# Pairing query heads over both partition halves in the attention of a two-layer block

**Trace summary.** How to read it: one execution, slowest core, us unless ns; L and a number is a source line. 1 busy time by engine, 2 the same in 40 slices (tenths; PEclk the granted TensorE clock), 3 DMA queues, 4 the chain that set the end, 5 groups by cost and what they waited for, 6 DMA issues and landing times.

```text
span 2660.5 us, 21275 instructions
## 1 busy us (share of the span) xinstructions
PE 2233.8 (84%) x8516; PEld 1070.4 (40%) x8516; DVE 757.7 (28%) x1738; ACT 365.0 (14%) x830; POOL 0.2 (0%) x4
## 2 busy tenths in 40 slices
PE   4978899996888898969799878888876978767997
PEld 2444544444433232325354432222222445336873
DVE  2154301124212221243421221111114558533001
ACT  1036410001100000001530110000000132201000
POOL 0000000000000000000000000000000000000000
PEclk8978799997898999989799889999997989778999
DMA  8103512211399999982364349999997101432341
GB/s 321 63 32 128 213 55 72 103 64 63 134 429 429 428 428 428 428 327 95 127 253 159 157 169 429 429 429 429 427 428 308 62 34 64 183 141 103 127 150 71
DMA packets 106261, 593.20 MB, mean 223 GB/s; under 512 B 8011, under 2 KB 11803, under 8 KB 81459
## 3 DMA queue, kind: packets, MB, share of 16 engines
q1 hardware_dynamic: 101907, 583.43, 54.3%
q10 hardware_dynamic: 4256, 8.41, 0.9%
HBM read 590.77 MB, written 1.05 MB: 222 GB/s over the span
## 4 chain that ended last, share of the span: by engine, by line
PE 70%; DMA 13%; DVE 12%; issue 3%; ACT 2%; ACTq 1%; DVEq 0%
PE bank L1355 22%; PE bank L1580 17%; DMA weight_ring<-in_w_up_e 9%; PE bank L624 6%; PE bank L1304 4%; DMA arena<-in_w_up_e 3%; PE bank L400 3%; PE bank L642 3%; PE bank L1607 3%; PE bank L1479 3%; PE bank L1321 3%; PE bank L1551 2%; PE bank L1568 2%; DVE arena L1891 1%; PE bank L1337 1%
## 5 line engine op out<-in xcount | busy, mean ns | idle before, releaser
L1355 PE MATMUL bank<-weight_ring,arena 128*128 128x512 f32 (+1 forms) x1408 | 599.9, 589 | 7.0 <-DVE small L1801 2.3
L1580 PE MATMUL bank<-weight_ring,arena 128*64 128x512 f32 (+1 forms) x1664 | 504.3, 652 | 114.4 <-DMA weight_ring<-in_w_up_e 90.7
L1355 PEld LDWEIGHTS bank<-weight_ring,arena 128*128 128x128 f32 x1408 | 269.6, 192 | 333.8 <-issue 324.3
L1580 PEld LDWEIGHTS bank<-weight_ring,arena 128*64 128x64 f32 (+1 forms) x1664 | 144.3, 134 | 381.9 <-issue 377.3
L1304 PE MATMUL bank<-const,arena 128*128 128x128 f32 (+3 forms) x818 | 135.6, 328 | 138.1 <-DVE arena L1753 62.6
L1580 PE MATMUL bank<-arena 128*64 128x512 f32 (+1 forms) x384 | 185.5, 640 | 19.1 <-DMA weight_ring<-in_w_up_e 14.6
L1304 PEld LDWEIGHTS bank<-const,arena 128*128 128x128 f32 (+3 forms) x818 | 119.7, 191 | 188.0 <-DVE arena L1753 66.0
L1607 PE MATMUL bank<-weight_ring,arena 128*64 128x512 f32 (+1 forms) x800 | 177.8, 593 | 0.4 <-DMA weight_ring<-in_w_down_e 0.4
L624 PE MATMUL bank<-arena,weight_ring 128*128 128x256 f32 x704 | 154.3, 383 | 1.0 <-DVE small L1801 1.0
L2333 ACT ACTIVATE arena<-bank 64x512 f32<-64x512 f32 (+1 forms) x64 | 37.7, 589 | 825.5 <-PE bank L1580 825.4
L624 PEld LDWEIGHTS bank<-arena,weight_ring 128*128 128x128 f32 x704 | 135.2, 192 | 20.1 <-DVE small L1801 1.4
(11 more groups left out here) (330 smaller groups left out, 1649.3 us busy)
## 6 DMA issues: line engine op xcount, KB each, us to landing
weight_ring<-in_w_gate_e SPq DMA_DIRECT2D x52, 2048.0 KB, 15.4
weight_ring<-in_w_up_e SPq DMA_DIRECT2D x52, 2048.0 KB, 12.3
weight_ring<-in_w_down_e SPq DMA_DIRECT2D x50, 2048.0 KB, 11.9
weight_ring<-in_w_ada SPq DMA_DIRECT2D x24, 2048.0 KB, 10.0
weight_ring<-in_w_in SPq DMA_DIRECT2D x23, 2048.0 KB, 8.2
arena<-in_w_down_e SPq DMA_DIRECT2D x14, 2048.0 KB, 14.2
arena<-in_w_gate_e SPq DMA_DIRECT2D x12, 2048.0 KB, 16.3
arena<-in_w_up_e SPq DMA_DIRECT2D x12, 2048.0 KB, 14.9
```

What stands on the lines that cost most here:

```text
L1355: mm = pe.matmul(b[:, 0:c1 - c0], lhs[:, k, t * P:t * P + P], slot_view(r)[:, k, c0:c1], start=(k == 0), stop=(k == ks - 1))
L1580: mm = pe.matmul(banks_[n][c:c + R, :], xgT[:, KH * half + k, e, 0:R], wide(r)[:, k, n * 512:n * 512 + 512], start=(half == 0 and k == 0), ...
```

**Starting point.**

| what | value |
|---|---|
| median of three runs | 2664.39 us (2661.04 to 2672.77) |
| profiled execution, its own time | 2662.35 us |
| its span in the trace | 2660.5 us |
| mean granted TensorE clock | 0.901 |
| TensorE busy | 2233.8 us (84%), 8516 matmul instructions |
| VectorE busy | 757.7 us (28%) |
| ScalarE busy | 365.0 us (14%) |
| chain that ended last | PE 70%, DMA 13%, DVE 12%, issue 3%, ACT 2% |
| DMA | 593.20 MB, mean 223 GB/s |

**Reference program.**

```python
def attend(q, k, v):                       # global branch; latent queries see context and latent keys
    s = einsum("bqhgd,bkhd->bhgqk", q, k) * HEAD_DIM ** -0.5
    return einsum("bhgqk,bkhd->bqhgd", softmax(s), v)

def window_attention(q_l, k_l, v_l, k_c, v_c, sink):
    # one softmax over [all context keys, latent keys with |i - j| <= 128, sink]
    ...
    p = softmax(concatenate([s_c, s_b, s_sink], axis=-1))
    ...

def sink_attention_ctx(q_c, k_c, v_c, sink):   # context queries: all context keys and the sink
    ...

def gated_merge(gate_cols, f_mix, o_g, o_w, w_br_fourier, w_br_global, w_br_window, w_out):
    g = sigmoid(gate_cols)                     # (..., 3, 1024)
    m = (g[..., 0, :] * (f_mix @ w_br_fourier) + g[..., 1, :] * (o_g @ w_br_global)
         + g[..., 2, :] * (o_w @ w_br_window))
    return m @ w_out

for l in range(2):
    mod = silu(c) @ w_ada[l] + b_ada[l]        # and the same for the context; shifts, scales, gates
    ...
```

**Patch.** Query heads are written into `Z` in another order, so that one turn of 128 columns puts one head that uses key head 0 on partitions 0 to 63 and one that uses key head 1 on partitions 64 to 127. Turned queries and keys are then copied out with whole-bank copies, the queries of the context tiles by ScalarE, and each group of four score products alternates between the two halves. Probabilities are turned head by head as they are normalized, values are multiplied in one pass per group, and the modulation product of a step comes after that product on TensorE and after the next step's normalization on VectorE. ScalarE copies the step's output before the exponentials of two steps ahead. Small instructions that only signalled are dropped; the weights of two branches are loaded in another row order, in two transfers each.

```diff
         Z = area(4096, TILES, Z_W)
-        qT = area(10240, 12, SEQ)
-        kT = area(13312, 4, 512)
+        qT = area(10240, 6, 512)
+        kT = area(13312, 2, 512)
         probs_buf = (area(15360, 4, 512), Z[:, :, 0:512])
...
-        def split_heads(b, pairs, dst, h0, cols, p0):
-            for odd in range(2):
-                src = b[64 * odd:64 * odd + 64, 0:pairs * P].rearrange("p (h i) -> p h i", i=P)
-                yield dst[p0:p0 + HD, h0 + odd:h0 + 2 * pairs:2, cols:cols + P], src
+        def z_pieces(t, u, b):
+            q = Z[:, t, GQ:GK].rearrange("p (j o d) -> p o j d", o=2, d=HD)
+            w = Z[:, t, WQ:WK].rearrange("p (j o d) -> p o j d", o=2, d=HD)
+            low, high = b[:, 0:256], b[:, 256:512]
+            if u == 0:
+                return (Z[:, t, 0:GQ], low), (q[:, 0], high.rearrange("p (j d) -> p j d", d=HD))
+            if u == 1:
+                return (q[:, 1], low.rearrange("p (j d) -> p j d", d=HD)), (Z[:, t, GK:WQ], high)
+            return (w, low.rearrange("p (o j d) -> p o j d", o=2, d=HD)), (Z[:, t, WK:Z_W], high)
...
                 pe.wait_ge(S("rope_ready"), due("rope_ready"))
-                for t in own:
-                    turn_q(t)
                 for t in tiles:
                     turn_k(t)
-                attention(l, len(own) // 2)
+                for t in own:
+                    turn_q(t, "DA"[t // 2])
+                heads_out = attention(l, len(own) // 2)
...
-            def turn_q(t):
-                pe.wait_ge(S("freeD"), due("freeD"))
...
+            def turn_q(t, pool):
+                for c0, pairs in ((GQ, 4), (WQ, 2)):
+                    pe.wait_ge(S("free" + pool), due("free" + pool))
+                    b = bank_of(pool, T.n["free" + pool])
+                    for j in range(pairs):
+                        mm = turn(b[:, j * P:j * P + P], Z[:, t, c0 + j * P:c0 + j * P + P])
+                    mm.then_inc(S("full" + pool), 1)
...
-                pe.wait_ge(S("qT_ready"), due("qT_ready", 8 * streams))
-                pe.wait_ge(S("kT_ready"), due("kT_ready", TILES))
+                pe.wait_ge(S("freeD"), POOL + T.n["freeD"])
+                pe.wait_ge(S("freeA"), POOL + T.n["freeA"])
                 groups = [(t // 2, t, grp) for t in range(2 * streams) for grp in range(3)]
...
                     k0 = 2 * s * P
-                    at = slice(64 * s, 64 * s + 64)
                     for h in range(4):
-                        kv = grp if grp < 2 else 2 + h // 2
+                        at = slice(HD * (h % 2), HD * (h % 2) + HD)
                         pe.wait_ge(S("freeD"), due("freeD"))
                         b = bank_of("D", T.n["freeD"])
-                        pe.matmul(b[:, 0:512 - k0], qT[at, 4 * grp + h, (t % 2) * P:(t % 2) * P + P],
-                                  kT[at, kv, k0:512], start=True, stop=True).then_inc(S("fullD"), 1)
+                        pe.matmul(b[:, 0:512 - k0], qT[at, 2 * grp + h // 2, t * P:t * P + P],
+                                  kT[at, grp // 2, k0:512], start=True, stop=True).then_inc(S("fullD"), 1)
...
                     keys = range(2 * s, TILES)
-                    pe.wait_ge(S("probs_ready"), due("probs_ready", 4))
-                    for kt in keys:
...
+                    per = TILES // len(keys)
+                    for h in range(4):
+                        if h % per == 0:
+                            pe.wait_ge(S("freeA"), due("freeA"))
+                            b = bank_of("A", T.n["freeA"])
+                        pe.wait_ge(S("probs_ready"), due("probs_ready"))
+                        for i in range(len(keys)):
+                            at = (per * i + h % per) * P
+                            mm = turn(b[:, at:at + P], probs[:, h, i * P:i * P + P])
+                        if h % per == per - 1:
+                            mm.then_inc(S("fullA"), 1)
+                    turned = T.n["freeA"]
+                    probs_turned_jobs[l, step] = turned
                     if step + 2 < len(groups):
                         scores(*groups[step + 2])
-                    if step in LATE_STEPS[l]:
-                        mod_step(*LATE_STEPS[l][step])
-                    pe.wait_ge(S("probsT_ready"), due("probsT_ready", len(keys)))
+                    pe.wait_ge(S("freeA"), POOL + turned)
                     pe.wait_ge(S("freeA"), due("freeA"))
...
                     pT = probsT.rearrange("p k (a two i) -> p k a two i", two=2, i=P)
-                    for part in ((slice(0, 2),) if grp < 2 else (slice(0, 1), slice(1, 2))):
-                        v0 = GV + HD * grp if grp < 2 else WV + HD * part.start
...
+                    v0 = GV if grp < 2 else WV
+                    for kt in keys:
+                        for odd in range(2):
+                            mm = pe.matmul(b[64 * odd:64 * odd + 64, 0:2 * P], Z[:, kt, v0 + HD * odd:v0 + HD * odd + HD],
+                                           pT[:, kt, :, odd, :], start=(kt == keys[0]), stop=(kt == keys[-1]))
                     mm.then_inc(S("fullA"), 1)
+                    if step in LATE_STEPS[l]:
+                        mod_step(*LATE_STEPS[l][step])
+                return T.n["freeA"]
...
             def take_q(t):
-                for pairs, h0 in ((4, 0), (2, 8)):
+                for j, pairs in ((0, 4), (4, 2)):
                     dve.wait_ge(S("fullD"), due("fullD"))
                     b = bank_of("D", T.n["fullD"])
-                    for n, (d, s) in enumerate(split_heads(b, pairs, qT, h0, (t % 2) * P, 64 * (t // 2))):
-                        signal = "freeD" if n else "dve_step"
...
+                    dve.tensor_copy(qT[:, j:j + pairs, t * P:t * P + P], b[:, 0:pairs * P].rearrange("p (j i) -> p j i", i=P)).then_inc(S("freeD"), 1)
+                    dve.wait_ge(S("freeD"), due("freeD"))
...
                     if step >= 2:
-                        dve.wait_ge(S("probs_turned"), due("probs_turned"))
+                        dve.wait_ge(S("fullA"), probs_turned_jobs[l, step - 2])
                     for h in range(4):
...
                             mask = zero.to_broadcast([P, nk])
-                        low = sinks[:, l, h:h + 1] if grp == 2 else -3.0e38
+                        head = h // 2 + 2 * (h % 2)
+                        low = sinks[:, l, head:head + 1] if grp == 2 else -3.0e38
                         dve.tensor_tensor_reduce(probs_buf[step % 2][:, h, 0:nk], b[:, 0:nk], mask, SCALE, low, ALU.add,
...
                         dve.wait_ge(S("freeD"), due("freeD"))
-                    dve.tensor_scalar(row_neg[step % 2], row_max, -1.0, None, ALU.mult).then_inc(S("scores_ready"), 1)
-                    dve.wait_ge(S("scores_ready"), due("scores_ready"))
+                    signal = "dve_step" if grp == 2 else "scores_ready"
+                    dve.tensor_scalar(row_neg[step % 2], row_max, -1.0, None, ALU.mult).then_inc(S(signal), 1)
+                    dve.wait_ge(S(signal), due(signal))
+                    if grp == 2:
+                        dve.tensor_tensor(sink_e[step % 2].rearrange("p (j o) -> p j o", o=2), sinks[:, l, :].rearrange("p (o j) -> p j o", o=2),
+                                          row_neg[step % 2].rearrange("p (j o) -> p j o", o=2), ALU.add).then_inc(S("scores_ready"), 1)
+                        dve.wait_ge(S("scores_ready"), due("scores_ready"))
...
                         dve.wait_ge(S("probs_ready"), due("probs_ready"))
+                    if step - 1 in LATE_STEPS[l]:
+                        mod_step(*LATE_STEPS[l][step - 1])
                     if step + 2 < len(groups):
                         take_scores(step + 2, *groups[step + 2])
-                    if step in LATE_STEPS[l]:
-                        mod_step(*LATE_STEPS[l][step])
-                dve.wait_ge(S("probs_turned"), due("probs_turned", min(2, len(groups))))
+                if len(groups) - 1 in LATE_STEPS[l]:
+                    mod_step(*LATE_STEPS[l][len(groups) - 1])
+                dve.wait_ge(S("fullA"), probs_turned_jobs[l, len(groups) - 1])
...
                             b = bank_of("D", T.n["fullD"])
-                            dve.tensor_copy(Z[:, t, u * 512:u * 512 + 512], b[:, :]).then_inc(S("freeD"), 1)
-                            dve.wait_ge(S("freeD"), due("freeD"))
+                            for n, (d, s) in enumerate(z_pieces(t, u, b)):
+                                signal = "freeD" if n else "dve_step"
+                                dve.tensor_copy(d, s).then_inc(S(signal), 1)
+                                dve.wait_ge(S(signal), due(signal))
                         elif u:
...
                     for h in range(4):
+                        signal = "exp_ready" if h == 3 and grp < 2 else "act_step"
                         act.activation(probs[:, h, 0:nk], probs[:, h, 0:nk], ACT.Exp, bias=neg[:, h:h + 1],
```

(55 more changed lines are left out.)

21 lines of the change are left out of this document (removed).

**Effect.** New time over old: 0.9723, so faster.

The kernel takes 2592.42 us (median of five runs, 2577.60 to 2596.43) against 2661.04 us before (five runs, 2655.95 to 2672.77): a ratio of 0.9723, interval 0.9695 to 0.9752, faster by 69 us. The forecast was 2607 us, range 2580 to 2636. The profiled execution of the changed kernel is its lowest, 2577.60 us, with a span of 2575.8 us; a second profile, further down, is of a run of 2594.38 us. The changed kernel's ten runs (five here, five further down with a median of 2578.83 us) lie at 2578 to 2580 us (five) or 2590 to 2596 us (five), so a cost counted from 2592.42 us may be up to 14 us larger.

The account below looks back on a forecast made before the run. Attention in both layers was taken as bound by a loop of short waits through TensorE, VectorE and ScalarE. Savings of 14, 6 and about 3, 36 and 12 made 71 us, less 15 for the clock: 2607 us, range 2580 to 2636.

Parts of the forecast that it names:

- The steps: Attention steps, both layers: 36 us saved (6 x 4 in layer 0, 6 x 2 in layer 1), plus 12 in six shorter context steps.
- ScalarE's pace of about 9 us: Layer 0's full steps: four evictions, four exponentials with sums and a wait for the values' product would set about 9 us.
- the weights set 10.7 us a step: Layer 1's steps: each wants 4 MB of weights, 10 us at 428 GB/s, so 10.7 us was allowed.
- The first groups of scores: First two score groups in each layer: pairs in two row halves overlap, 7 us instead of 14, saving 14 over both layers.
- The turning of queries: Ahead of the scores: whole-bank query copies on two engines leave some 3 of 9 us, saving 6 in layer 0, about 3 in layer 1.
- The 15 us taken off for a lower clock: Allowance against the summed saving: TensorE will idle more and its clock may stay low, so 15 us less gain.
- The feared case: Attention steps of 14 us and more, kernel about 2680 us, if halves don't overlap and low clock doubles values' product; slower 0.04.

**Why the prediction was right in its size and wrong in some of its reasons.**

**The main cause.** Attention lost 77 us: 48 in its steps, 15 in the first groups of scores, 14 ahead of them. The steps are a loop over three engines with two limits, and the change lowered both. The first is the round between TensorE and VectorE: 13.07 us in layer 1 before, 9.26 after, because VectorE's modulation row, reciprocal and four normalizations (0.69, 0.70, 0.19 and four of 0.50) no longer stand between TensorE's products, and scores take 1.92 us instead of 3.63.

Which part did this can be read from the second step of layer 1 (from its first turning of probabilities to the next step's), which ran at a clock of 0.99 to 1.00 in every profile. It took 13.39 us before and 9.26 after. With the old order of the work alone put back (the modulation ahead of the values' product on TensorE and ahead of the next normalization on VectorE) it took 10.57 us, with VectorE's modulation row back on the chain; with scores in one row half alone (the upper heads left out, the lower ones computed twice) 10.97, with TensorE busy throughout; with turning in one piece alone (only when all four heads are normalized) 9.26; with ScalarE's signals alone 10.97. With these four and VectorE's query copies repeated it took 13.39 us, and without the signals 13.39 too, so there it is the first three that count. One by one they cost 3.0 of the 4.1 us. The rest appears only together: with the old order alone one normalization stands on the chain, with the parts back together all four. The old order and turning in one piece were not put back as a pair.

The second limit is ScalarE's own work between one product with the values and the next. With its small signalling instructions put back alone (and the sink's exponentials one head at a time), layer 0's first full steps took 11.3 us (22.6 for two, ScalarE busy for 15.7); without them they take 9.2 (18.5 and 12.3). A lower clock has a share in this: the values' product on that path took 2.65 us with them and 1.95 without.

No part carries the gain alone. With the five parts put back together the kernel took 2653.2 us against 2661.0 before the change; with the same but the signals it took 2656.6. So the signals were free while the round was long, and cost 25 us (2617.2 against 2592.4; 38 against the changed kernel's second median, 2578.8) once it was short. The old order alone (2580.0 us) and turning in one piece alone (2585.2 us) cost nothing that the totals show.

**The steps: right in their sum, in part by luck.** The prediction took 24 and 12 us off layer 0's full and short steps and 12 off layer 1's. From the first turning of probabilities on, layer 0 lost 138.74 - 102.74 = 36.0 us and layer 1 74.82 - 62.75 = 12.1 (7.8 in a second profile). But layer 0's six full steps lost 19.5 us (76.4 to 56.8) and its six short ones 16.5 (62.4 to 45.9): one term was too large and the other too small by as much. The prediction took 13.5 us a full step from the first four; all six average 12.7. ScalarE's pace of about 9 us in layer 0 was 9.2, and putting its signals back alone made attention there 19 us longer. It did not say that those signals had to go for this. In layer 1 it let the weights set 10.7 us a step. The six average 10.5, but in the second to fourth TensorE's own products set the time: 9.26 (1.90 + 1.92 + 1.88 + 3.57), and 2.02 more in the two that also turn a modulation row.

**The first groups of scores: right in size, with half of the reason.** It wanted 14 us over both layers from products that overlap in the two row halves. The time from the first score to the first turning fell by 7.4 us in each layer, 14.7 together. But the old groups also ran at a granted clock of 0.50 for all of their 14 us, and the new ones at 0.90. With products over all 128 rows (two heads summed), which don't overlap, at 1.00 and 0.87, that time is 10.40 and 11.89 us, against 10.02 and 10.05 in the changed kernel and 17.40 before: the clock alone gives most of the gain. With VectorE's query copies repeated, the halves overlapped at 0.65 and 0.80, and it was 11.24 and 11.23 us, so most of the gain was also there at a lower clock. With scores in one row half alone, without overlap and at 0.55 and 0.50, it was 14.53 and 15.95 us. The two don't add up, as TensorE then leaves the path: in the changed kernel's layer 0 the chain holds 1.15 us of score products, 3.0 of VectorE's passes over them and 4.7 of ScalarE's table load and exponentials. And 1.5 us of the 7.4 come from turning head by head (11.50 and 11.52 us with turning in one piece). The failed step is the one that put the 14.00 us down to one row half's products not overlapping, and didn't ask what half clock made of them. What overlap gives at 0.50 was not run.

The overlap itself is there: eight instructions end in 1.92 us in two halves and in 3.63 in one. The Trainium skill, "TensorEngine Tiling (Array Packing)", Key Properties, says that different tiles can load weights and multiply in parallel, and the trace agrees. The same page of the Trainium skill, PSUM Bottleneck, says that copies out of PSUM may become the limit after a fourfold speedup of TensorE; in the first groups, with two tiles, the trace agrees in part: VectorE, which reads the scores out of PSUM, is busy for 6.71 of 10.02 us and TensorE for 5.31, but ScalarE's exponentials stand on the chain as well.

**The turning of queries: right in its term, with a term left out.** It gave 6 and 3 us, from VectorE's query copies. Repeating these copies alone delayed the scores by 6.0 and 2.3 us, as said. But the scores began 9.5 and 4.7 us sooner in the changed kernel, and the rest, 3.5 and 2.4 us, lies elsewhere. Before, the scores waited in the end for ScalarE's half-bank copies of the keys (L2238, its timeline), whose last signal ended at 1276.07, 0.10 us ahead of the first score:

```profile
1274.00 1.61 ACT L2238 ACTIVATE arena<-bank 64x256 f32<-64x256 f32 x4
1275.64 0.20 ACT L2240 ACTIVATE small<-small 128x1 f32<-128x1 f32 x1
1275.87 0.20 ACT L2242 ACTIVATE small<-small 128x1 f32<-128x1 f32 x1
```

The profile put that wait under "issue" (3.26 us on the chain at 1272.91). The key copies and their place behind the queries were not put back alone.

**The 15 us taken off for a lower clock: wrong.** In layer 0's steps the clock rose from 0.78 to 0.91, in layer 1's it went from 0.98 to 0.96 (0.88 in the second profile). Without that allowance the sum, 71 us, would have met the measured 69. The feared case, steps of 14 us and 2680 us in all, didn't come: the values' product, which the exponentials now wait for, took 1.9 us.

**What to carry to other kernels.**

Where a loop runs over several engines, write down the round of each pair and the busy sum of each engine in one step: a part that is off the longest of them is free to drop and free to keep, until that one is shortened. So judge a cleanup (here signals of 0.2 us) against the step as it will be, undo parts together as well as one by one, and compare one step at a steady clock where the totals scatter. When a stretch is to be halved by overlap, read its granted clock first, as half of the time may be the clock's.

**What the hardware showed that was not expected.**

TensorE in one row half kept, or fell to, half clock with no gap in its work. With scores in one half, layer 0's first groups began at a clock of 1.00 and went on at 0.50 while TensorE stayed busy (windows of that run):

```profile
165.40:166.40 1.00, 0.93 (x2) 0.48 (x3) 0.00 (x0) 0.00 (x0) 0.00 (x0) 1.00 0.00 0
166.40:168.00 1.60, 1.60 (x4) 0.79 (x3) 0.72 (x3) 0.00 (x0) 0.00 (x0) 0.65 0.00 0
168.00:170.00 2.00, 2.00 (x3) 0.67 (x2) 0.99 (x3) 0.00 (x0) 0.00 (x0) 0.50 0.00 0
```

Over all rows the same stretch stayed at 1.00, and in layer 1 it rose from 0.50 to 1.00 on the way (1217.21 to 1225.8 us). Among other products, scores in one row half did run at 1.00 (layer 1's second step, 10.97 us). Levels of 0.50 and 1.00 are 1.2 and 2.4 GHz. Why a row half by itself doesn't hold the clock up is not shown by these runs.

The changed kernel's two profiles differ by 16.7 us, at a mean clock of 0.917 and 0.908, in many small pieces: 2.6 us ahead of layer 0's attention, 6.0 in the attention of both layers, 1.5 between them and 6.6 behind. What makes one run slower is not shown.
